# First attention on pairs of heads: two row halves for the scores, two column halves for the V products, PSUM banks split by use

## The chip, the cores and the metric

The kernel runs on one core of a Trainium2 chip. A core has five engines that work side by side and wait for each other by semaphores: TensorE (PE in the profile; its weight loads are PEld) multiplies into PSUM, VectorE (DVE) and ScalarE (ACT) read and write PSUM and SBUF, GpSimd (POOL) works on SBUF only, SyncE (SP) issues most transfers. PSUM has eight banks of 512 float32 columns on 128 partitions. The metric is the device time of one execution in microseconds, less is better.

## What is computed

Two transformer blocks in a row on one sequence of 1024 tokens, width 1024, all float32. Only the attention of the first block changes. It has 16 heads of 64, keys and values come out of a latent of 128, each query looks at the keys that an index score selected (at most 256, causal), and a bias by distance is added:

```python
q_lat = jnp.einsum("bshd,hdc->bshc", q, w_uk)
logits = jnp.einsum("bqhc,bqkc->bhqk", qb, c_sel) * scale
logits = logits + jnp.moveaxis(rel_bias[t5_bucket(dist)], -1, 1)
logits = jnp.where((dist >= 0)[:, None], logits, -jnp.inf)
p = jax.nn.softmax(logits, axis=-1)
out = jnp.einsum("bhqk,bqkc->bqhc", p, c_sel)
att = jnp.einsum("bshc,hdc->bshd", att_lat, w_uv)
```

The kernel doesn't gather. It makes keys (`ukT` times the latent) and values of all heads, scores each block of 128 queries against all keys up to its own, and adds a mask that is huge at keys not selected.

## The kernel before

The program is one sequence of phases, each engine with its own instruction stream. The first attention lies between the projections of the first block (queries, z, gates) and the convolution channels `("xc", j)` of its state-space part, in which TensorE multiplies without a pause. Later stages (state-space scan, feed-forward, the second block's attention in parts "m", "d" and "e") aren't touched, but for counts in their waits. In part "d", the differential one, scores use 32 rows of the array, and successive maps lie in different row groups and different banks.

**Units.** A unit is one head h and one block i of 128 queries; it has nk = i + 1 blocks of keys, 128 units in all, head by head. Per head TensorE first makes `("kk", h)`, the head's keys written twice, on both halves of the partitions (float32, `uk_twice` prepared by GpSimd). ScalarE (L1391, L1392) and VectorE (`stack_lows`, L1681) then split keys and queries into a high and a low part of float32r, stacked on the 128 rows so that two single-pass products (high keys, low keys) give a score of float32 quality. The step s of the loop does S(s), the scores of unit s; T(s-4), the transposes of its probabilities, up to four blocks of 128 x 128 in one bank; and every fourth unit, six steps late, a V product of 512 queries, whose 128 output rows are those of the pair of heads and of which one half is kept.

**Per unit** VectorE subtracts the bias from the last 256 columns in PSUM (L1681), takes mask and maximum in one custom instruction that writes the probability buffer and frees the bank (L1832), and two steps later inverts the sum (L1840) and scales the row (L1842). ScalarE does the exponential with its sum (L1402), copies the transposes of an older unit out of PSUM (L1292), and copies V products. So the order on TensorE is S, keys of the next head, T, V product; on ScalarE exponential first, then copies.

**Buffers.** Five probability buffers (`probs1`), and PSUM banks in rotation: `bank(name, n)` takes the next n banks round the eight, and a producer waits (`vacated`) until the last user of the bank has been emptied (`written`, `empty`). `full` and `completed` are the other direction.

Weight tiles `("x", j)` of the next stage come into the place of v; the first four loads wait for V products of the attention, GpSimd splits three of them inside the loop and the others after it (`split_weights`, a cast L1175 and a subtraction L1177). The split of hidden tile k (`high_part` on ScalarE, L1295, `low_part` on VectorE) is done inside the loop too (`split_at1`).

## Time and profile before

| | us |
|---|---|
| median of 3 runs (3573.50 to 3575.41) | 3574.91 |
| the profiled execution, its own time | 3577.13 |
| its span in the trace | 3575.2 |
| PE busy | 3283.7 |
| DVE busy | 1841.7 |
| ACT busy | 971.4 |
| POOL busy | 901.1 |

The mean granted clock of TensorE in it is 0.943 of 2.4 GHz. Busy times are unions of the instructions' spans; a matmul's span holds its passage through the array, so a busy PE is not one at its peak. Differences are to be taken from the profiled execution's own time.

### The profile page before, as it was taken

To read this page: it belongs to the slowest core of one execution; us is meant where nothing else is said; L and a number is where in the kernel's file an instruction comes from. 1 tells how busy PE (TensorE), PEld (TensorE's weight loads), DVE (VectorE), ACT (ScalarE), POOL (GpSimd) and SP (SyncE) were. 2 spreads that over 40 slices of the span, in tenths; PEclk is the share of its full clock that TensorE was granted. 3 is DMA by queue.
4 is the path that set the end of the run, shared out by engine and by line. 5 is a ranking of instruction groups with operands and counts; after the bars stand their busy time and mean duration, and the time that the engine had idled before them with its cause. 6 is when DMAs were issued, how large, how long until landed. Compare 5 with 4: busy or idle time off the path is not lost.

```text
span 3575.2 us, 36793 instructions
## 1 busy us (share of the span) xinstructions
PE 3283.7 (92%) x14026; PEld 2485.9 (70%) x14026; DVE 1841.7 (52%) x3008; ACT 971.4 (27%) x1810; POOL 901.1 (25%) x566
## 2 busy tenths in 40 slices
PE   7999999878779998989999999998997998899898
PEld 4577788555557886668887788887866886555467
DVE  1599991566664447871331544443334326756551
ACT  2420111355552003560001100001214114654340
POOL 0132332000002324653332433332233352100002
PEclk9899999898989999999999999999998999998679
DMA  8012332100001110112332111112112110000012
GB/s 207 12 48 66 91 103 93 60 18 8 17 18 42 48 41 34 44 48 95 102 133 89 36 52 49 47 48 100 61 53 78 48 47 15 1 1 12 0 50 81
DMA packets 185861, 196.37 MB, mean 55 GB/s; under 512 B 12257, under 2 KB 152029, under 8 KB 184029
## 3 DMA queue, kind: packets, MB, share of 16 engines
q1 hardware_dynamic: 170669, 142.08, 13.6%
q10 hardware_dynamic: 15024, 51.98, 3.9%
q8 instruction: 114, 1.87, 0.2%
q14 instruction: 54, 0.44, 0.0%
HBM read 153.15 MB, written 40.89 MB: 54 GB/s over the span
## 4 chain that ended last, share of the span: by engine, by line
PE 69%; DVE 9%; issue 9%; ACT 4%; POOL 4%; DMA 2%; DVEq 2%; POOLq 1%; ACTq 1%; SPq 0%
PE psum L625 66%; PE psum L629 3%; DVE arena L1681 3%; DVE arena L1684 2%; DVE rounded L1681 1%; ACT arena L1292 1%; POOL stat L1166 1%; POOL arena L1220 1%; DVE arena L1832 1%; DMA arena<-z_d 1%; POOL rounded L1177 1%; ACT arena L1402 1%; POOL arena L1237 1%; DVE arena L2207 1%; ACTq L1298 0%
## 5 line engine op out<-in xcount | busy, mean ns | idle before, releaser
L625 PE MATMUL psum<-rounded,rounded 128*128 128x512 f32 (+2 forms) x9504 | 2200.6, 392 | 85.1 <-DVE rounded L1681 44.8
L625 PEld LDWEIGHTS psum<-rounded,rounded 128*128 128x128 f32 x9504 | 1799.7, 191 | 458.0 <-issue 89.0
L625 PE MATMUL psum<-arena 128*128 128x512 f32 (+15 forms) x2450 | 778.9, 494 | 38.3 <-ACT arena L1292 15.5
L1175 POOL CAST rounded<-arena 128x1024 fp32r<-128x1024 f32 (+1 forms) x190 | 205.9, 1084 | 1738.2 <-DMA arena<-in_w_in 826.3
L625 PEld LDWEIGHTS psum<-arena 128*128 128x128 f32 (+4 forms) x2450 | 408.2, 205 | 334.2 <-issue 269.1
L1292 ACT ACTIVATE arena<-psum 128x512 f32<-128x512 f32 (+9 forms) x572 | 307.2, 566 | 754.4 <-PE psum L625 707.3
L1177 POOL TENSOR_TENSOR rounded<-arena,rounded 128x1024 fp32r<-128x1024 f32 (+1 forms) x190 | 466.6, 2456 | 28.2 <-issue 1.3
L629 PE MATMUL psum<-ident,arena 128*128 128x128 f32 (+1 forms) x1816 | 303.6, 313 | 150.4 <-ACT arena L1292 48.7
L629 PEld LDWEIGHTS psum<-ident,arena 128*128 128x128 f32 (+1 forms) x1816 | 242.6, 159 | 239.9 <-issue 92.0
L1681 DVE TENSOR_TENSOR arena<-arena,psum 128x512 f32<-128x512 f32 (+1 forms) x176 | 125.8, 733 | 355.2 <-PE psum L625 335.4
L1681 DVE TENSOR_TENSOR rounded<-arena,rounded 128x1024 fp32r<-128x1024 f32 (+1 forms) x132 | 198.2, 1532 | 210.8 <-ACT rounded L1295 210.2
L1295 ACT ACTIVATE rounded<-arena 128x1024 fp32r<-128x1024 f32 x116 | 117.1, 1051 | 389.9 <-PE psum L625 182.9
L1166 POOL TENSOR_TENSOR stat<-stat,neghalf 128x1 f32<-128x1 f32 (+4 forms) x65 | 97.1, 1502 | 484.6 <-DVE stat L1689 484.6
L1684 DVE SCALAR_TENSOR_TENSOR arena<-psum,cols,arena 128x1023 f32<-128x1023 f32 (+1 forms) x160 | 205.0, 1281 | 10.7 <-issue 0.4
L1992 DVE TENSOR_SCALAR arena<-psum,cols 128x1024 f32<-128x1024 f32 x44 | 59.1, 1344 | 271.6 <-PE psum L625 271.6
L1762 DVE MATCH_REPLACE8 arena<-arena 128x384 f32<-128x384 f32 (+2 forms) x192 | 165.8, 876 | 0.0
L2207 DVE CUSTOM_DVE_ANT_0 arena<-psum,strip 128x256 f32<-128x256 f32 (+7 forms) x128 | 95.8, 754 | 128.1 <-PE psum L625 127.1
L1759 DVE MAX8 arena<-arena 128x8 f32<-128x384 f32 (+2 forms) x192 | 155.5, 879 | 10.6 <-issue 10.6
L1681 DVE TENSOR_TENSOR arena<-arena 128x1024 f32<-128x1024 f32 (+3 forms) x114 | 85.1, 764 | 131.1 <-ACT arena L1292 124.3
L1402 ACT ACTIVATE arena<-arena,negmax 128x128 f32<-128x128 f32 (+7 forms) x128 | 99.1, 774 | 172.7 <-DVE negmax L1832 172.1
L1517 ACT ACTIVATE arena<-arena 128x1024 f32<-128x1024 f32 x22 | 23.4, 1062 | 450.2 <-DVE arena L1684 450.2
L1651 ACT ACTIVATE arena<-arena,negmax 128x256 f32<-128x256 f32 (+7 forms) x128 | 99.1, 774 | 166.6 <-DVE negmax L2207 165.6
(137 smaller groups left out, 1505.0 us busy)
## 6 DMA issues: line engine op xcount, KB each, us to landing
arena<-in_w_in SPq DMA_DIRECT2D x84, 512.0 KB, 3.8
arena<-in_w_ffn_up SPq DMA_DIRECT2D x44, 512.0 KB, 3.8
arena<-in_w_ffn_down SPq DMA_DIRECT2D x22, 512.0 KB, 3.6
z_d<-arena ACTq DMA_DIRECT2D x32, 256.0 KB, 3.0
gate_d<-arena ACTq DMA_DIRECT2D x16, 512.0 KB, 3.9
arena<-in_w_ssm_out SPq DMA_DIRECT2D x16, 512.0 KB, 4.0
arena<-z_d SPq DMA_DIRECT2D x8, 1024.0 KB, 4.8
arena<-gate_d ACTq DMA_DIRECT2D x16, 512.0 KB, 3.3
```

Of the source, the lines that this page charges most:

```text
L625: return pe.matmul(out, lhsT, rhs, start=start, stop=stop)
L629: return pe.transpose(out, src, ident[0:n, 0:n])
L1166: pool.tensor_tensor(out=v, in0=v, in1=neghalf[:, 0:1].broadcast_to(list(v.shape)), op=ALU.pow).then_inc(rstd_ready, 1)
L1175: pool.tensor_copy(high_part, raw)
L1177: pool.tensor_tensor(out=low_part, in0=raw, in1=high_part.bitcast(F32), op=ALU.subtract).then_inc(weights_split, 1)
L1292: act.activation(out, src, func, scale=scale).then_inc(empty(name), 1)
L1402: act.activation(p, p, ACT.Exp, scale=-1.0, bias=negmax[:, s % 4:s % 4 + 1], accum_out=rsum[:, s % 8:s % 8 + 1]).then_inc(exp_ready, 1)
L1681: return dve.tensor_tensor(out=out, in0=a, in1=b, op=op)
L1684: return dve.scalar_tensor_tensor(out=out, in0=a, scalar=scalar, in1=b, op0=op0, op1=op1)
L1759: dve.max(top8[:, n, :], sc)
L1762: dve.match_replace(sc, top8[:, n, :], sc, TAKEN)
L2207: dve.tensor_tensor_reduce(out=probs2[probs_slot(s)][:, 0:w], in0=psum_of(name)[:, 0:w], in1=u["mask"], scale=1.0, scalar=3e38, op0=ALU.ad ...
```

## The change

The unit becomes one block of queries of a pair of heads j: 64 units. All keys of all heads are made before the loop as plain float32 (`kT`, two heads on the two halves of the partitions), together with v. The scores of the two heads are float32 products with 64 rows each, issued in turn: head 0 on rows 0 to 63, head 1 on rows 64 to 127, into different banks. With up to four blocks of keys a pair's scores take two banks (0 and 1, or 2 and 3, in turn); with more they take banks 0 to 3. Transposes go round banks 4 to 6, V products have bank 7. A V product is now 256 queries wide, comes after every second unit, and puts head 0 on output partitions 0 to 63 and head 1 on 64 to 127 (64 weight columns each). The lags are three steps for transposes and four for V products, TensorE's order in a step is T, V product, S, and ScalarE copies transposes ahead of its exponentials. There are three pairs of probability buffers. The bias is subtracted for both heads in one instruction, the sums are inverted in one, VectorE scales the even head's row and GpSimd the odd one's. The bias is held for two pairs, and ScalarE issues the load of the next. The stacking and its splits are gone. Of the weight tiles, one is split inside the loop.

The diff, with most removed lines cut (they stand in the kernel above):

```diff
-            b = turn[0] if turn[0] + n <= 8 else 0
+        def bank(name, n=1, place=None):
+            b = place if place is not None else turn[0] if turn[0] + n <= 8 else 0
...
-            w_cols(("x", j), w_in, 0, 8, O_X + P * j, P, ("PV", "a", 4 * j + 3, 1) if j < 4 else 0, True)
+            w_cols(("x", j), w_in, 0, 8, O_X + P * j, P, ("PV", "a", 2 * j + 1, 3) if j < 4 else 0, True)
...
-        biasT = at(31.3125, HEADS, 256)
-        ukT, uvT = at(35.3125, D), at(36.3125, D)
+        bias_pair = [at(31.3125 + 0.5 * n, 2, 256) for n in range(2)]
+        ukT, uvT = at(35.5, D), at(36.5, D)
...
+        kT, v = at(16, KT, S), at(41, KT, S)
...
-        probs1 = [at(off, S) for off in (25, 26, 27, 28, 39.9375)]
-        PT_STEP = 384
-        pT1 = (22, 36.3125)
-        kshi, kslo = [[rounded(16 + 2 * n + m) for n in range(2)] for m in range(2)]
-        qstack = [rounded(20 + n) for n in range(2)]
-        uk_twice = [at(23.625 + 0.125 * n, P) for n in range(2)]
-        def pT1_columns(u, b):
-            d = b - 4 * (u["i"] // 4)
-            start = (2048 + d * PT_STEP if u["i"] >= 4 else d * PT_STEP) if d >= 0 else b * 512
-            return pT1[u["i"] // 4] + start / Kf
+        probs1 = [[at(off, S) for off in offs] for offs in ((24, 25), (26, 27), (28, 32.5))]
+        pT1 = [[33.5 + 1.5 * m for m in range(2)], [36.5 + 2 * m for m in range(2)]]
...
+                units1.append(dict(
+                    i=i, nk=i + 1, j=j, q=[qT[64 * m:64 * m + 64, j, i * P:(i + 1) * P] for m in range(2)],
+                    k=[kT[64 * m:64 * m + 64, j, :] for m in range(2)],
...
+        T_LAG1, PV_LAG1 = 3, 4
         STEPS1 = N1 + PV_LAG1 + 1
...
+        summed_at1 = {n + PV_LAG1: n for n, u in enumerate(units1) if u["i"] % 2}
+        split_at1 = {TT * j + TT - 1 + PV_LAG1 + 5: j for j in range(KT - 1)}
+        def pT1_at(u, m, b):
+            return pT1[u["i"] // 2 % 2][m] + b * 256 / Kf
+        def scores_bank(n):
+            return (0, 4) if units1[n]["nk"] > 4 else (2 * (n % 2), 2)
+        def scores_of(n):
+            return psum_of(("S", n)).rearrange("p (m k) -> p m k", m=2)
...
@@ -789,58 +791,55 @@
             pe.wait_ge(phase_done, 4 * 1)
...
+            for j in range(8):
                 for half in range(2):
...
+                    out = bank(("kT", j, half))
+                    pe.wait_ge(*vacated(("kT", j, half)))
+                    mm(out, ukT[:, j * P:(j + 1) * P], ckvT[:, half * 512:half * 512 + 512]).then_inc(full(("kT", j, half)), 1)
+                for half in range(2):
+                    out = bank(("v", j, half))
+                    pe.wait_ge(*vacated(("v", j, half)))
+                    mm(out, ckvT[:, j * P:(j + 1) * P], uvT[:, half * 512:half * 512 + 512]).then_inc(full(("v", j, half)), 1)
+            turns = 0
             for s in range(STEPS1):
+                if 0 <= s - T_LAG1 < N1:
+                    n = s - T_LAG1
+                    u = units1[n]
+                    for m in range(2):
+                        probs = probs1[n % 3][m]
+                        pe.wait_ge(odd_ready if m else even_ready, n + 1)
+                        for grp in range(last_group(u) + 1):
+                            four(("T", n, m, grp), [probs[:, b * P:(b + 1) * P] for b in range(4 * grp, min(4 * grp + 4, u["nk"]))],
+                                 4 + turns % 3)
+                            turns += 1
+                if s in summed_at1:
+                    n = summed_at1[s]
+                    u = units1[n]
+                    name = "PV", "a", u["j"], u["i"] // 2
+                    pe.wait_ge(*written(("T", n, 1, last_group(u))))
+                    if n == 1:
+                        pe.wait_ge(*written(("v", TT - 1, 1)))
+                    out = bank(name, 1, 7)
+                    pe.wait_ge(*vacated(name))
+                    for b in range(u["nk"]):
+                        lo = P if b == u["i"] else 0
+                        for m in range(2):
+                            last = mm(out[64 * m:64 * m + 64, lo:256], v[:, u["j"], b * P + 64 * m:b * P + 64 * m + 64],
+                                      at(pT1_at(u, m, b) + lo / Kf, 256 - lo), b == 0, b == u["i"])
+                    last.then_inc(full(name), 1)
                 if s < N1:
                     u, name = units1[s], ("S", s)
                     if u["i"] == 0:
...
+                        pe.wait_ge(*written(("kT", u["j"], 1)))
+                    place, n = scores_bank(s)
+                    bank(name, n, place)
+                    for k in range(n):
+                        pe.wait_ge(*vacated(name, k))
+                    out = scores_of(s)
                     for lo, hi in chunks(u["nk"] * P):
...
+                        for m in range(2):
+                            last = mm(out[:, m, lo:hi], u["q"][m], u["k"][m][:, lo:hi])
                     last.then_inc(full(name), 1)
             end_phase(pe)
...
@@ -1199,15 +1198,14 @@
             split_weights(*[("gate", g, j) for g in range(2) for j in range(KT)])
             end_phase(pool)
             pool.wait_ge(phase_done, 4 * 1)
-            for h in range(HEADS):
-                if h >= 2:
-                    pool.wait_ge(*completed(("kk", h - 2)))
-                pool.tensor_copy(uk_twice[h % 2].rearrange("p (a b) -> p a b", b=HD),
-                                 ukT[:, h * HD:(h + 1) * HD].unsqueeze(1).broadcast_to([P, 2, HD])).then_inc(uk_doubled, 1)
-                if h in (6, 10, 14):
-                    split_weights(("x", h // 4 - 1))
+            for n in range(N1):
+                if n == N1 - TT:
+                    split_weights(("x", 0))
+                p, c = probs1[n % 3][1][:, 0:units1[n]["nk"] * P], 2 * n + 1
+                pool.wait_ge(sum_inverted, n + 1)
+                pool.tensor_scalar(p, p, rinv[:, c % 8:c % 8 + 1], None, ALU.mult).then_inc(odd_ready, 1)
             end_phase(pool)
-            split_weights(*[("x", j) for j in range(3, XT)])
+            split_weights(*[("x", j) for j in range(1, XT)])
             end_phase(pool)
             pool.wait_ge(phase_done, 4 * 3)
...
@@ -1384,44 +1382,45 @@
             end_phase(act)
             act.wait_ge(phase_done, 4 * 1)
...
+            for j in range(8):
+                for half in range(2):
+                    copy(kT[:, j, half * 512:half * 512 + 512], ("kT", j, half))
             for s in range(STEPS1):
...
+                if 0 <= s - T_LAG1 < N1:
+                    n = s - T_LAG1
+                    u = units1[n]
+                    if n >= 4:
+                        before_it = units1[n - 4 + n % 2]
+                        act.wait_ge(*completed(("PV", "a", before_it["j"], before_it["i"] // 2)))
+                    here = slice((u["i"] % 2) * P, (u["i"] % 2 + 1) * P)
+                    for m in range(2):
+                        for grp in range(last_group(u) + 1):
+                            name = ("T", n, m, grp)
+                            w = min(4, u["nk"] - 4 * grp)
+                            copy(at(pT1_at(u, m, 4 * grp), 4, 256)[:, 0:w, here], name,
+                                 psum_of(name)[:, 0:w * P].rearrange("p (a b) -> p a b", b=P))
                 if s < N1:
                     u = units1[s]
...
+                    w = u["nk"] * P
+                    for m in range(2):
+                        c = 2 * s + m
+                        if m == 0:
+                            act.wait_ge(maximum1, s + 1)
+                        else:
+                            act.wait_ge(*written(("S", s)))
+                        p = probs1[s % 3][m][:, 0:w]
+                        act.activation(p, p, ACT.Exp, scale=-1.0, bias=negmax[:, c % 4:c % 4 + 1],
+                                       accum_out=rsum[:, c % 8:c % 8 + 1]).then_inc(exp_ready, 1)
+                    if u["i"] == 1 and 1 <= u["j"] < KT - 1:
+                        act.dma_start(bias_pair[(u["j"] + 1) % 2], bias_rows(u["j"] + 1)).then_inc(bias_in, 16)
                 if s - 1 in summed_at1:
                     u = units1[summed_at1[s - 1]]
...
+                    name = "PV", "a", u["j"], u["i"] // 2
+                    copy(attT[:, u["j"], 256 * (u["i"] // 2):256 * (u["i"] // 2) + 256], name, psum_of(name)[:, 0:256])
+                    if u["i"] == TT - 1:
                         act.wait_ge(*written(name))
...
+                        act.dma_start(attT_d[:, u["j"] * S:(u["j"] + 1) * S], attT[:, u["j"], :]).then_inc(attT_out, 16)
                 if s in split_at1:
                     k = split_at1[s]
                     act.wait_ge(attT_out, 16 * (k + 1))
...
@@ -1798,48 +1797,39 @@
             end_phase(dve)
             dve.wait_ge(phase_done, 4 * 1)
...
             for tt in range(TT):
                 for half in range(2):
                     dve.wait_ge(*completed(("v", tt, half)))
                     dve.tensor_copy(v[:, 4 * half:4 * half + 4, tt * P:(tt + 1) * P],
                                     psum_of(("v", tt, half)).rearrange("p (a b) -> p a b", b=P)).then_inc(empty(("v", tt, half)), 1)
...
             for s in range(STEPS1):
...
                 if s < N1:
                     u, name = units1[s], ("S", s)
                     w = u["nk"] * P
                     dve.wait_ge(*completed(name))
...
+                    if u["i"] == 0:
+                        dve.wait_ge(bias_in, 16 * max(2, u["j"] + 1))
+                    out = scores_of(s)
                     lo = max(0, w - 256)
...
+                    tt_(out[:, :, lo:w], out[:, :, lo:w], bias_pair[u["j"] % 2][:, :, 256 - (w - lo):256], ALU.subtract)
+                if 1 <= s <= N1:
+                    c = 2 * (s - 1)
+                    dve.wait_ge(exp_ready, c + 2)
+                    dve.reciprocal(rinv[:, c % 8:c % 8 + 2], rsum[:, c % 8:c % 8 + 2]).then_inc(sum_inverted, 1)
                     dve.drain()
...
+                    p = probs1[(s - 1) % 3][0][:, 0:units1[s - 1]["nk"] * P]
+                    dve.tensor_scalar(p, p, rinv[:, c % 8:c % 8 + 1], None, ALU.mult).then_inc(even_ready, 1)
+                if s < N1:
                     dve.drain()
...
+                    for m in range(2):
+                        c = 2 * s + m
+                        if s >= 3:
+                            dve.wait_ge(*completed(("T", s - 3, m, last_group(units1[s - 3]))))
+                        ins = dve.tensor_tensor_reduce(
+                            out=probs1[s % 3][m][:, 0:w], in0=out[:, m, 0:w], in1=u["mask"], scale=1.0, scalar=3e38,
+                            op0=ALU.add, op1=ALU.min, accum_out=negmax[:, c % 4:c % 4 + 1])
+                        ins.then_inc(maximum1 if m == 0 else empty(name), 1)
                 if s in split_at1:
                     k = split_at1[s]
                     low_part(("hB", k), hBlo[k], hT[:, k, :], hBhi[k])
...
```

## Rows read from the trace of the kernel before

**Rows 1.** The page: shares of the chain that ended last, and its costliest group.

```profile
PE 69%; DVE 9%; issue 9%; ACT 4%; POOL 4%; DMA 2%; DVEq 2%; POOLq 1%; ACTq 1%; SPq 0%
...
L625 PE MATMUL psum<-rounded,rounded 128*128 128x512 f32 (+2 forms) x9504 | 2200.6, 392 | 85.1 <-DVE rounded L1681 44.8
```

**Rows 2.** Windows (us, busy PE, PEld, DVE, ACT, POOL, PEclk): loop, two heads, m, d.

```profile
667.50:1096.60 429.10, 334.27 (x1399) 228.10 (x1398) 270.43 (x678) 236.85 (x516) 15.28 (x19) 0.90 0.04 13
...
823.80:875.90 52.10, 41.20 (x173) 28.60 (x171) 31.62 (x80) 28.67 (x62) 0.59 (x2) 0.87 0.03 11
3100.00:3260.00 160.00, 151.13 (x639) 91.41 (x637) 89.59 (x257) 85.42 (x211) 0.00 (x0) 1.00 0.02 4
3260.00:3420.00 160.00, 145.10 (x422) 76.36 (x422) 97.52 (x214) 68.00 (x165) 10.07 (x5) 0.65 0.01 4
```

**Rows 3.** Chain of waits inside the loop, in order of time: start, us, what.

```profile
1067.26 0.71 ACT arena L1402 x2
1067.97 1.34 ACT arena L1292 x3
```

**Rows 4.** Timeline: first products, two of their weight loads, transposes, next stage.

```profile
648.77 18.16 PE L625 MATMUL psum<-arena 128*128 128x512 f32 x36 [4.36 <-POOL arena L1205]
...
654.75 0.19 PEld L625 LDWEIGHTS psum<-arena 128*128 128x128 f32 x1 [0.24 <-issue]
655.18 0.19 PEld L625 LDWEIGHTS psum<-arena 128*128 128x128 f32 x1 [0.24 <-issue]
...
1030.85 0.60 PE L629 MATMUL psum<-ident,arena 128*128 128x128 f32 x4
...
1097.26 0.93 PE L625 MATMUL psum<-rounded,rounded 128*128 128x512 f32 x3 [0.37 <-issue]
```

**Rows 5.** Groups by form: 3399.8 to 3403.7 (part d), 3410.7 to 3438.8 (part e); granted clock.

```profile
L625 PE MATMUL psum<-arena 32*128 32x512 f32 x6 | 3.8, 1110 | 0.0
...
L625 PE MATMUL psum<-scan,arena 64*128 64x256 f32 x56 | 21.7, 630 | 0.0
...
3399.90:3403.70 3.80, 3.80 (x10) 1.28 (x10) 2.66 (x5) 2.09 (x5) 0.00 (x0) 0.50 0.00 0
```

**Rows 6.** Groups by form, 640 to 1100: busy us, mean ns, idle before.

```profile
L1292 ACT ACTIVATE arena<-psum 128x512 f32<-128x512 f32 x96 | 54.3, 583 | 2.6 <-PE psum L629 2.3
L1681 DVE TENSOR_TENSOR psum<-psum,arena 128x256 f32<-128x256 f32 x112 | 47.9, 427 | 84.7 <-PE psum L625 84.3
...
L1832 DVE CUSTOM_DVE_ANT_0 arena<-psum,arena 128x1024 f32<-128x1024 f32 x16 | 19.6, 1224 | 2.2 <-issue 0.5
...
L1402 ACT ACTIVATE arena<-arena,negmax 128x1024 f32<-128x1024 f32 x16 | 18.4, 1151 | 7.3 <-DVE negmax L1832 7.3
...
L1842 DVE TENSOR_SCALAR arena<-arena,rinv 128x1024 f32<-128x1024 f32 x16 | 12.1, 753 | 1.2
...
L1292 ACT ACTIVATE arena<-psum 128x256 f32<-128x256 f32 x32 | 11.8, 368 | 0.0
...
L1402 ACT ACTIVATE arena<-arena,negmax 128x128 f32<-128x128 f32 x16 | 6.4, 397 | 27.0 <-DVE negmax L1832 27.0
...
L1832 DVE CUSTOM_DVE_ANT_0 arena<-psum,strip 128x128 f32<-128x128 f32 x16 | 4.7, 291 | 1.8
L1681 DVE TENSOR_TENSOR psum<-psum,arena 128x128 f32<-128x128 f32 x16 | 4.6, 291 | 0.0
L1842 DVE TENSOR_SCALAR arena<-arena,rinv 128x128 f32<-128x128 f32 x16 | 4.6, 286 | 1.2
```

**Rows 7.** Timeline: GpSimd's work, and a scaling of VectorE beside it.

```profile
652.59 0.30 POOL L1205 COPY arena<-arena 128x128 f32<-128x128 f32 x1 [3.72 <-PE psum L625]
...
895.80 1.04 POOL L1175 CAST rounded<-arena 128x1024 fp32r<-128x1024 f32 x1 [43.68 <-DMA arena<-in_w_in]
...
896.99 2.36 POOL L1177 TENSOR_TENSOR rounded<-arena,rounded 128x1024 fp32r<-128x1024 f32 x1
...
897.03 2.73 DVE L1842 TENSOR_SCALAR arena<-arena,rinv 128x768 f32<-128x768 f32 x1
```

More of the change, by code:

```diff
@@ L629, in tr, with four @@
                 return pe.transpose(out, src, ident[0:n, 0:n])
[L631 to L633 removed]
+            def four(name, blocks, place=None):
+                out = bank(name, 1, place)
                 pe.wait_ge(*vacated(name))
```

135 lines of the change are left out of this document (12 added, 123 removed).

## Prediction

> **What bounds the kernel now.** I read the page first, then windows, groups by form, the chain of waits and the timeline. TensorE has 69% of the chain that ended last [rows 1], a mean over stages, so only the first attention counts here. It runs from its first product at 648.77 to the next stage's first at 1097.26, 448.5 us [rows 4]: 18.7 of prologue and 429 of 128 units [rows 2]. Two heads take about 52.1 us; in such a window TensorE is busy 41.2, VectorE 31.6, ScalarE 28.7, GpSimd 0.6. Nothing is saturated. The chain of waits [rows 3] walks exponential, copy, transposes, V products, scores, bias, maximum: a loop over four engines, loosened by five probability buffers and eight rotating banks. The change touches just that slack.
>
> **TensorE's work per pair.** A float32 product is two records, 0.43 us apart at 512 columns [rows 4], so 0.86. Old scores cost per head 4608 columns twice at 0.23 per 512 (2200.6 us over 9504, [rows 1]), 8.3 a pair; V products 4608 columns, 7.7 a head, 15.4 a pair; 72 transposes at about 0.11 ((0.60-0.27)/3, [rows 4]), 7.9; doubled keys 4 x 0.86 = 3.4: 35.0. After: float32 scores 7.7 a head, V products 7.7 a head, transposes as before; the key products move ahead of the loop.
>
> Do halves overlap? Scores of 32 rows do: six 512-column records of two units took 3.8 us at 1.2 GHz, where in line they need 6 x 0.86 = 5.1, even with nothing else in that time [rows 5]; 64-row products that stay in one half do not (56 in 21.7 us, 0.39 each at 256 columns). I take row halves as fully parallel: scores 7.7 a pair. No row has column halves; the bounds are 7.7 (parallel) and 15.4 (in line). I take 7.7, nearest to the row-half rows. New sum 23.3.
>
> The Trainium skill (TensorEngine Tiling (Array Packing), Theoretical Speedup) gives up to 2x for either half, and its PSUM Bottleneck section speaks against the change: tiling speeds up TensorE but not the emptying of PSUM. By the first alone the stage would lose 11.7 us a pair; by the second, little. This trace agrees with neither alone; the loop below decides.
>
> **The new loop.** With over 512 keys, S(s) of both heads fills banks 0 to 3, so TensorE can't start S(s) until VectorE's second maximum of s-1 has ended (call it D). Ahead of S(s) in TensorE's queue stand the transposes T(s-3) and the V product. T of a unit with over 512 keys has four groups in three banks: its last group waits for ScalarE's first copy, which stands behind both exponentials of s-1, the second of which starts at D. A V product waits for bank 7, and the previous one's copy stands behind the exponentials too. So what five buffers and eight banks kept apart becomes one ring.
>
> Durations from [rows 6], linear between widths 128 and 1024: exponential e 0.40 to 1.15 (+0.10 for its accumulator read), maximum m 0.29 to 1.22, scaling t 0.29 to 0.75, copies 0.58 (512) and 0.37 (256), split copy 1.01 (by the step between these), bias 0.43 for one block of each head and 0.70 for two (0.43 plus the same step twice). Handovers 0.05; a switch of shape, first weights and array tail 0.1 + 0.11 + 0.2 around a score group; halves parallel at 0.213 per 128 keys. After its scores VectorE needs bias + 0.17 (reciprocal) + t + 0.10 + 2m. D to D for keys 1 to 8 blocks, at 2.4 GHz:
> - 1: 0.05 + e 1.25 + copy 0.58 + 0.05, 2 transposes 0.22, S 0.62, VectorE 2.03 = 4.8
> - 2: e 0.5, V copy 0.37, split copy 1.01, copy 0.58, 0.1 = 2.6; 3 transposes 0.33, V product 2.35 + 0.15, S 0.83, VectorE 2.10 = 8.3
> - 3: 1.29, transposes 0.44, S 1.05, VectorE 2.44 = 5.2
> - 4: 1.18 (e and the V copy), V product 3.35, S 1.26, VectorE 2.77 = 8.55
> - 5: 0.05, S 1.47, VectorE 3.10 = 4.6
> - 6: 1.40 (as 4), V product 0.74, S 1.69, VectorE 3.44 = 7.3
> - 7: 0.05, S 1.90, VectorE 3.77 = 5.7
> - 8: 2.19, transpose 0.11, V product 1.64, S 2.11, VectorE 4.18 = 10.2
>
> Sum 54.8, against 52.1 measured, though TensorE streams 11.7 less.
>
> **The clock.** Of the 54.8, 17.3 us are TensorE streaming on the ring (scores 7.7, V 7.7, transposes 1.1, weights 0.8); they scale with the clock. Rows show the granted clock by stretch [rows 2]: 1.00 where TensorE was busy 151 of 160 us, 0.90 in this stage, 0.65 in the differential part, whose scores are also parallel row groups and whose engine waits between groups; the scores of [rows 5], in that part, ran at 1.2 GHz. The new loop streams 23.3 of 55 us, against 35.0 of 52 before, in clusters parted by waits of 3 to 5 us, so I take 0.65, its nearest row; 0.90 is the other bound. 17.3 x (1/0.65 - 1) = 9.3, a pair 64.1.
>
> **Edits off the ring.** GpSimd's scaling of the odd head costs 0.30 to 1.04 by the copy and cast rows [rows 7]; T(s) comes three units later, so at nothing, unless it takes VectorE's turn (rival 3). Bias loads of pairs 2 to 7 are issued by ScalarE a pair (60 us) ahead of use; hidden. Dropped: stacking, ScalarE 2.1 and VectorE 2.4 a head, which shortens no link above. Weight slots: GpSimd splits tile x0 before the last pair, x1 to x3 after its loop; 3.4 us each (1.04 + 2.36) against 10.9 of TensorE per tile (48 x 0.23), hidden. SP's order is unchanged; its gates come at the same pair ends.
>
> **The sum.** Prologue: 32 float32 products (16 keys, 16 v) x 0.86 = 27.5 + 2.5 for the slow start seen before (36 records in 18.16 where 15.5 were due, [rows 4]) = 30.0. First pair, without older transposes and V products: 35.0 + 4.3 of clock = 39.3. Seven pairs: 448.7. Tail: three lagged units of copies (2.2 each), the last two V products and their copies, 13, plus 4 of clock = 17. Total 535.0, +0.4 to the next stage. Against 448.5: +87. The profiled execution's own time is 3577.1 (span 3575.2, 1.9 around it), 2 above the median of the three runs shown; 3577 + 87 = 3664.
>
> **Rivals.** (1) The clock stays at 0.90: 17.3 x 0.11 = 1.9 a pair; 7 x 56.7 + 36 + 30 + 14 = 477, +29, 3606. For it: the old loop had waits too. Against: two thirds of its streaming. (2) Column halves don't overlap, the part of the change that would then do nothing: V products on the ring double, +7.7 a pair. With the clock of (1), which more streaming favours, 8 x 8.6 = 69 more, 3675; at 0.65, 8 x 11.8 = 94 more, 3758. I put it at 3710. (3) GpSimd goes first: both engines are released by the same reciprocal. In [rows 7] a scaling of 768 columns, 0.62 by the line through [rows 6], took 2.73 because a GpSimd instruction had begun 0.04 us earlier. If that happens each time, the ring gains GpSimd's 0.30 to 1.04, 5.4 a pair, 43 in all: 3707. The Trainium skill (SBUF — State Buffer, Who interferes with whom) has the rule: one shared port pair, held for a whole instruction by whichever engine starts first. (4) Faster: TensorE's queue still paces, as 69% of the chain would have it. That holds if VectorE finds the next scores ready whenever it ends, which four banks would allow only if TensorE's wait at D were short beside its backlog. Then 11.7 a pair comes off, 8 x 11.7 = 94, less 11.3 of prologue: 3494.
>
> **How the numbers follow.** Forecast 0.60; clock at 0.90 0.15; column halves in line 0.09; GpSimd first 0.09; TensorE paces 0.04; a ring looser than written, within 0.2% 0.03. About 0.2% is what a measurement of this kernel can tell from none. Slower holds 0.93, same 0.03, faster 0.04. Range: from the high-clock case's 3606, a little lower as its streaming may be shorter, 3600, to past rival 3 and part of 2, 3735.
>
> **What the profile will show.** Scores: records of the two heads starting within 0.02 us, a group of 1024 keys in about 2 us at 2.4 GHz. V products the same with 64 columns; if each starts only as the other half's ends, rival 2. ScalarE's copy, not VectorE, ending the waits of transposes; VectorE waiting on TensorE for over a third of the stage. Granted clock between 0.6 and 0.75. Two heads in 60 to 68 us. VectorE scalings of 0.29 to 0.75, or over 1 us for rival 3. The later stages unchanged. I would be wrong if the loop took under 52 us a pair: then a link of the ring isn't there, most likely the wait of the last transpose group for ScalarE.

## The result and the profile after

The changed kernel takes 3660.45 us (median of 4 runs, 3659.58 to 3661.46) where the kernel before takes 3574.73 in the same measurement (4 runs, 3573.5 to 3575.41). The ratio is 1.024, 95% interval 1.0223 to 1.0258: slower, by 86 us. The prediction was 3664.

The profiled execution took 3661.13 us, its span is 3659.4. Two lines of the page of the changed kernel, in the form of [rows 1]:

```profile
PE 68%; DVE 10%; issue 9%; ACT 4%; POOL 4%; DMA 2%; DVEq 1%; POOLq 1%; ACTq 1%; SPq 0%
...
L627 PE MATMUL psum<-rounded,rounded 128*128 128x512 f32 (+1 forms) x9120 | 2086.2, 391 | 61.4 <-DVE rounded L1680 44.7
```

The page hardly moves: one point of the chain went from PE to DVE. The loss shows only in the stage. Windows of the changed kernel (the columns of [rows 2]): prologue, loop with tail, two heads, and the scores of one unit.

```profile
650.80:681.70 30.90, 30.36 (x64) 13.04 (x64) 10.89 (x16) 10.84 (x17) 0.00 (x0) 0.91 0.33 136
681.70:1185.00 503.30, 316.28 (x1600) 189.04 (x1600) 182.39 (x456) 194.67 (x487) 140.41 (x70) 0.74 0.04 14
...
938.00:1004.00 66.00, 41.23 (x206) 24.29 (x204) 23.00 (x57) 24.48 (x61) 15.88 (x8) 0.71 0.07 21
...
959.90:963.20 3.30, 3.25 (x8) 1.26 (x8) 0.00 (x0) 1.86 (x4) 0.00 (x0) 0.50 0.00 0
```

From its first product at 650.80 to the next stage's at 1185.06 the stage takes 534.3 us where it took 448.5 [rows 4]: 86 more, so all of the loss is here. A pair takes 64.3 us. In 66 us VectorE and ScalarE are busy 23.0 and 24.5, less than [rows 2] show for 52 us: they didn't become the bound, they wait. So does TensorE, at a lower clock, 0.74 against 0.90.

Who waits for whom, by groups by form between 640 and 1190 of the changed kernel:

```profile
L631 PE MATMUL psum<-ident,arena 128*128 128x128 f32 x576 | 109.7, 340 | 101.2 <-ACT arena L1290 100.5 <-DVE arena L1822 0.5 <-POOL arena L1206 0.2
L627 PE MATMUL psum<-arena 128*64 128x256 f32 x512 | 97.7, 547 | 45.2 <-ACT arena L1290 45.2
...
L627 PE MATMUL psum<-arena 64*128 64x512 f32 x192 | 68.8, 811 | 39.2 <-DVE negmax L1829 39.2
...
L1680 DVE TENSOR_TENSOR psum<-psum,arena 128x512 f32<-128x512 f32 x56 | 39.2, 700 | 256.9 <-PE psum L627 256.9
...
L1206 POOL TENSOR_SCALAR arena<-arena,rinv 128x1024 f32<-128x1024 f32 x8 | 27.1, 3381 | 30.6 <-DVE rinv L1819 30.6
```

TensorE's transposes wait 101 us and its V products 45, both for a copy by ScalarE (L1290), its scores 39 for VectorE's maximum. VectorE's first instruction of a unit, the subtraction of the bias, waits 257 us for the scores in the units of two and more key blocks (281 with those of one block); the subtractions of before waited 84 [rows 6]. These waits are the sides of one ring.

The chain of waits of the changed kernel through two links of it, the units of 7 and 8 key blocks (start, us, what):

```profile
959.95 3.37 PE psum L627 x8
963.34 0.70 DVE psum L1680
964.20 0.62 DVE arena L1822
964.95 1.09 DVE arena L1829
966.09 1.04 ACT arena L1413
967.12 1.12 ACT arena L1413 x2
968.24 0.76 ACT arena L1290 x2
969.05 0.48 PE psum L631
969.52 5.57 PE psum L627 x24
975.12 0.70 DVE psum L1680
```

Read downward: scores, bias, scaling, maximum, both exponentials, ScalarE's copy, one transpose, then V product and scores together, bias again. TensorE stood still for 4.59 us before that one transpose, and all its V product came after it.

### The profile page after: what moved, and what is told of

Read it like the earlier page. It is cut to its first block, busy times and chain, and to the rows that moved or that the text cites. A ratio compares the mean times of both kernels' runs of the same rounds, so it can differ in the third digit from the quotient of the medians.

```text
span 3659.4 us, 36918 instructions
## 1 busy us (share of the span) xinstructions
PE 3273.9 (89%) x14250; PEld 2448.8 (67%) x14250; DVE 1750.3 (48%) x2784; ACT 936.5 (26%) x1794; POOL 1027.6 (28%) x614
## 3 DMA queue, kind: packets, MB, share of 16 engines
q8 instruction: 115, 1.88, 0.2%
## 4 chain that ended last, share of the span: by engine, by line
PE 68%; DVE 10%; issue 9%; ACT 4%; POOL 4%; DMA 2%; DVEq 1%; POOLq 1%; ACTq 1%; SPq 0%
PE psum L627 65%; PE psum L631 3%; DVE arena L1680 3%; ACT arena L1413 2%; DVE arena L1683 2%; DVE arena L1829 1%; POOL stat L1165 1%; DVE rounded L1680 1%; POOL arena L1218 1%; ACT arena L1290 1%; DVE psum L1680 1%; DMA arena<-z_d 1%; POOL rounded L1176 1%; DVE arena L1822 1%; POOL arena L1235 1%
## 5 line engine op out<-in xcount | busy, mean ns | idle before, releaser
L627 PE MATMUL psum<-rounded,rounded 128*128 128x512 f32 (+1 forms) x9120 | 2086.2, 391 | 61.4 <-DVE rounded L1680 44.7
L627 PEld LDWEIGHTS psum<-rounded,rounded 128*128 128x128 f32 x9120 | 1723.9, 189 | 423.3 <-issue 61.4
L627 PE MATMUL psum<-arena 128*128 128x512 f32 (+12 forms) x3058 | 830.2, 513 | 115.7 <-ACT arena L1290 53.3
L627 PEld LDWEIGHTS psum<-arena 128*128 128x128 f32 (+5 forms) x3058 | 433.2, 207 | 424.4 <-issue 345.8
L1290 ACT ACTIVATE arena<-psum 128x512 f32<-128x512 f32 (+8 forms) x588 | 305.4, 557 | 782.2 <-PE psum L627 730.3
L631 PE MATMUL psum<-ident,arena 128*128 128x128 f32 (+1 forms) x1816 | 311.6, 323 | 191.3 <-ACT arena L1290 100.8
L1680 DVE TENSOR_TENSOR rounded<-arena,rounded 128x1024 fp32r<-128x1024 f32 x116 | 178.4, 1573 | 210.5 <-ACT rounded L1293 210.4
L1206 POOL TENSOR_SCALAR arena<-arena,rinv 128x128 f32<-128x128 f32 (+3 forms) x64 | 129.4, 2023 | 431.7 <-DVE rinv L1819 431.7
L1680 DVE TENSOR_TENSOR psum<-psum,arena 128x512 f32<-128x512 f32 (+1 forms) x64 | 42.6, 666 | 280.5 <-PE psum L627 280.5
```

Of the source, the lines that this page charges most:

```text
L627: return pe.matmul(out, lhsT, rhs, start=start, stop=stop)
L631: return pe.transpose(out, src, ident[0:n, 0:n])
L1206: pool.tensor_scalar(p, p, rinv[:, c % 8:c % 8 + 1], None, ALU.mult).then_inc(odd_ready, 1)
L1290: act.activation(out, src, func, scale=scale).then_inc(empty(name), 1)
L1680: return dve.tensor_tensor(out=out, in0=a, in1=b, op=op)
```

## The experiments

Each changes the changed kernel, unless it says otherwise. "Link" is the time from the end of the second maximum of one unit to that of the next; eight links make a pair. Means are over pairs 2 to 8. The changed kernel's links, for 1 to 8 key blocks, are 5.3, 9.9, 5.3, 10.1, 5.0, 9.4, 7.1 and 12.2, in all 64.3. The kernel before was measured again with every group of runs and took 3569 to 3575 us (medians), so a difference of two medians below can carry some 6 us that no edit made; the links, taken from traces, show what an edit did to the loop.

**Scores first.** Is it the order on TensorE that closes the ring?

```diff
             for s in range(STEPS1):
+                if s < N1:
+                    u, name = units1[s], ("S", s)
+                    ...
                 if 0 <= s - T_LAG1 < N1:
                     n = s - T_LAG1
                     ...
                 if s in summed_at1:
                     n = summed_at1[s]
                     ...
-                if s < N1:
-                    u, name = units1[s], ("S", s)
-                    ...
```

> Changed kernel, but in each step of TensorE's loop the scores of this pair of maxima are issued ahead of the transposes and the V product of earlier blocks, instead of behind them. Theory (order): the stage's loop is a ring in which the scores wait behind the last transpose group, and that group behind ScalarE's copies and exponentials. With the scores first that link goes; what is left from one second maximum to the next is, for 5 to 8 key blocks, scores + subtraction + scaling + two maxima (4.6, 5.2, 5.9, 6.7 us) and for 1 to 4 blocks VectorE's own work (about 3.4 us each): some 36 to 42 us per pair of heads instead of 64.3, so 3660 - 8 x 22 to 28 = 3435 to 3485 us. Rival (only moved): the maximum still waits for the transposes of three steps back, which now start later; the wait moves from TensorE to VectorE, 58 to 64 us per pair, 3610 to 3660 us.

Measured: 3496.57 us, ratio to the kernel before 0.9784 (0.9761 to 0.9807). The links fall to 3.0, 5.2, 3.8, 3.5, 6.1, 6.1, 6.2, 7.7, in all 41.6, and the granted clock between 681 and 1006 is 0.88. Groups by form of this kernel, 640 to 1190:

```profile
L631 PE MATMUL psum<-ident,arena 128*128 128x128 f32 x576 | 89.6, 298 | 11.7 <-ACT arena L1290 10.9
...
L627 PE MATMUL psum<-arena 128*64 128x256 f32 x512 | 64.4, 394 | 7.7 <-ACT arena L1290 7.7
...
L1680 DVE TENSOR_TENSOR psum<-psum,arena 128x512 f32<-128x512 f32 x56 | 39.1, 698 | 106.4 <-PE psum L627 106.3
```

The transposes' wait went from 101 to 12 us, that of the V products from 45 to 8 and VectorE's for scores from 257 to 106, without one instruction less. The rival (the wait only moves) falls. The total is 12 us above the range I gave: 22.7 us a pair came off, as expected, but over seven pairs; in the first, which starts without older transposes, hardly anything could.

**V copy early.** ScalarE copies a V product at the head of the next step.

```diff
             for s in range(STEPS1):
+                if s - 1 in summed_at1:
+                    u = units1[summed_at1[s - 1]]
+                    name = "PV", "a", u["j"], u["i"] // 2
+                    copy(attT[:, u["j"], 256 * (u["i"] // 2):256 * (u["i"] // 2) + 256], name, psum_of(name)[:, 0:256])
...
                 if 0 <= s - T_LAG1 < N1:
...
-                if s - 1 in summed_at1:
-                    ...
```

> Changed kernel, but ScalarE copies a V product at the head of the step after it instead of behind that step's exponentials. Theory: TensorE's next V product waits for bank 7 in the steps of 4 and 6 key blocks, about 1.2 us each, and that wait lies in the ring: 2.4 us per pair less, 8 x 2.4 = 19 us, 3641 us. Rival: the copy (0.4 us, four per pair) now stands ahead of the copies of the transposes, which are in the ring themselves, and takes 1.6 us per pair back: 3654 us or no change.

Measured: 3613.85 us, ratio 1.0099 (1.0079 to 1.012): 47 us less than the changed kernel, not 19. The links of 4 and 6 blocks fell from 10.1 to 6.4 and from 9.4 to 5.3, and a pair takes 56.6 us. Over seven pairs that is 54 us; in the profiled execution the stages behind the loop took 7 us more, which the edit doesn't explain. I had priced the wait alone. With bank 7 free TensorE does the V product while it would wait for the maximum anyway, and the product leaves the ring with the wait, wholly at 6 blocks, in part at 4. Timeline of TensorE in this kernel:

```profile
974.05 2.00 PE L627 MATMUL psum<-arena 64*128 64x512 f32 x8 [2.44 <-DVE negmax L1829]
...
977.45 1.13 PE L627 MATMUL psum<-arena 128*64 128x256 f32 x8
979.48 1.56 PE L627 MATMUL psum<-arena 64*128 64x512 f32 x8 [0.90 <-DVE negmax L1829]
```

At 977.45 the small V product of the 6-block link runs in the shadow, and the scores behind it wait only for the maximum.

**VectorE scales both heads.** GpSimd scales nothing; this tests rival 3, and whether VectorE's time is in the ring.

```diff
-                pool.tensor_scalar(p, p, rinv[:, c % 8:c % 8 + 1], None, ALU.mult).then_inc(odd_ready, 1)
...
+                    for m, ready in enumerate((even_ready, odd_ready)):
+                        p = probs1[(s - 1) % 3][m][:, 0:units1[s - 1]["nk"] * P]
+                        dve.tensor_scalar(p, p, rinv[:, (c + m) % 8:(c + m) % 8 + 1], None, ALU.mult).then_inc(ready, 1)
```

> Changed kernel, but the odd head's scaling is done by VectorE behind the even head's, and GpSimd scales nothing. Theory (GpSimd's 0.68 to 3.38 us scalings lie off the ring and take nothing from VectorE): the second scaling of 0.29 to 0.75 us enters the ring in every step, 4.2 us per pair, 8 x 4.2 = +33 us, 3694 us. Rival (GpSimd's scaling is late, or takes VectorE's time): odd transposes wait for GpSimd, which this edit ends; no change or faster, 3661 us or less.

Measured: 3693.76 us, ratio 1.033 (1.0306 to 1.0353), 33 us more, 4.4 a pair. The rival (no change or faster) falls, and GpSimd took next to nothing from the ring.

**V products head by head.** Do the column halves run side by side because of the order of issue?

```diff
-                    for b in range(u["nk"]):
-                        lo = P if b == u["i"] else 0
-                        for m in range(2):
+                    for m in range(2):
+                        for b in range(u["nk"]):
+                            lo = P if b == u["i"] else 0
```

> Changed kernel, but of a V product first all key blocks of the even head are multiplied (columns 0 to 63 of the array), then all of the odd head, instead of in turn. Theory (halves run beside each other only when neighbours in the queue are in different halves): V products take twice their 12.2 us per pair, and those of 6 and 8 blocks, and partly the others, lie in the ring: +6 to +12 us per pair, less what the clock gives back, 3700 to 3755 us. Rival (the order of issue does not matter): 3661 us.

Measured: 3716.04 us, ratio 1.0395 (1.0369 to 1.0421). Windows of this kernel over one V product of 8 blocks, 16 records of the even head issued ahead of 16 of the odd:

```profile
955.90:961.10 5.20, 5.13 (x12) 2.82 (x13) 0.00 (x0) 0.25 (x2) 0.00 (x0) 0.50 0.00 0
961.10:964.78 3.68, 3.68 (x21) 2.39 (x19) 0.00 (x0) 0.00 (x0) 0.00 (x0) 0.91 0.00 0
```

Twelve records pass alone. Then the odd head starts, with four records of the even head still to come, and its own last twelve are alone again.

**Scores head by head.** The same edit in the scores' loops (`for m` outside `for lo, hi`), which matters for 5 to 8 key blocks.

> Changed kernel, but the scores of 5 to 8 key blocks (two products per head) are issued head by head, even low, even high, odd low, odd high, instead of in turn. Theory (products start in the order of issue, and only a neighbour in the queue on the other row half runs beside one): the even head's second product still runs beside the odd head's first, so each such unit takes 512 columns longer, 0.85 us at 2.4 GHz and 1.15 us at the 0.74 of this stage, 3.4 to 4.6 us per pair in the ring, 8 x that = 27 to 37 us, 3688 to 3698 us. Rival A (no overlap at all without strict turns): the four units lose their whole second head, 5.5 to 7.5 us per pair, 3705 to 3721 us. Rival B (order does not matter): 3661 us.

Measured: 3665.95 us, ratio 1.0261 (1.024 to 1.0283), within 0.2% of the changed kernel, and a pair takes 64.3 us in both. My theory that only neighbours overlap fell. Of a unit of 7 blocks, in the window that answers to the last one of the changed kernel above:

```profile
958.70:962.03 3.33, 3.27 (x8) 1.30 (x8) 0.00 (x0) 1.88 (x4) 0.00 (x0) 0.51 0.00 0
```

Eight records in 3.3 us in either order. The odd head's first record starts with the even head's, though four records stand between.

**V products in fours.** Four key blocks of the even head, four of the odd, and so on, with the theory mended to "four records ahead are allowed".

```diff
+                    for m, b in [(m, b) for b0 in range(0, u["nk"], 4) for m in range(2) for b in range(b0, min(b0 + 4, u["nk"]))]:
```

> Changed kernel, but V products are issued four key blocks of the even head, four of the odd head, and so on. Theory (a product can start beside one on the other half while at most two products, four records, are ahead of it in the queue, as the two runs in line showed: scores in line cost nothing, V in line showed the odd head starting with four records left): sums of 2 blocks lose nothing, those of 4, 6 and 8 blocks two products each, six per pair of 0.43 us at 2.4 GHz, 0.58 us at 0.74: 2.6 to 3.5 us per pair, 8 x that = 21 to 28 us, 3682 to 3689 us. Rival A (the halves look further ahead): 3661 us. Rival B (neighbours only): as in line, 3716 us.

Measured: 3693.95 us, ratio 1.035 (1.0331 to 1.0369); 3.8 us a pair more, slightly above the 2.6 to 3.5 (and 3694 us above the 3682 to 3689), and far from both rivals. Windows of this kernel over a V product of 8 blocks, and the stretch behind:

```profile
948.50:950.23 1.73, 1.72 (x4) 0.95 (x5) 0.00 (x0) 0.19 (x2) 0.00 (x0) 0.50 0.00 0
950.23:953.90 3.67, 3.67 (x21) 2.47 (x21) 0.00 (x0) 0.00 (x0) 0.00 (x0) 0.59 0.00 0
```

Four records alone, then both halves; the odd head's last four are alone again.

**Filler for the clock.** Products that compute nothing, into the bank that the next transposes overwrite, where TensorE waits anyway.

```diff
+                if warm is not None:
+                    mm(out[:, 0:512], ident[:, :], warm)
...
+                                 kT[:, u["j"], 0:512] if (m, grp) in ((0, 0), (0, 1)) else None)
```

> Changed kernel with work added that computes nothing: one float32 product of 512 columns into the bank of the first transpose group of every unit, and into that of the second group of the units with 5 to 8 key blocks, ahead of the transposes that overwrite it: 12 products of 0.85 us per pair at a place where TensorE otherwise waits. Theory (clock): the granted clock of the stage rises from 0.74 to 0.85 or more, the streaming in the ring shortens, the loop takes 60 to 62 us per pair instead of 64.3, 3625 to 3645 us although work was added. Rival (the added work is in the ring and the clock is not what costs): up to +10 us per pair, 3661 to 3745 us.

Measured: 3637.87 us, ratio 1.0175 (1.0153 to 1.0197): 23 us faster with 96 products more. From 690 to 1130 the granted clock is 0.84, in the changed kernel 0.73, and a pair takes 60.9.

**More filler.** Twenty products a pair: besides those twelve, one ahead of the odd head's transposes of small units, and one just ahead of the scores of each large one.

```diff
+                if s < N1 and units1[s]["nk"] > 4 and turns:
+                    b, count = owner[4 + turns % 3]
+                    pe.wait_ge(evacuated[b], count + 1)
+                    mm(psum[:, b, :], ident[:, :], kT[:, units1[s]["j"], 0:512])
```

> Changed kernel with 20 products of 512 columns per pair that compute nothing: the 12 of the first filler, one more ahead of the odd head's transposes of the units of 1 to 4 key blocks, and one ahead of the scores of the units of 5 to 8. Theory (loop = a + b / granted clock; 64.27 us at 0.73 and 60.88 us at 0.84 give b = 18.8 and a = 38.5): if the clock reaches 1.00 the loop takes 57.3 us per pair, 3661 - 56 = 3605 us, and at 0.95 58.3 us, 3613 us. Rival (more filler enters the ring, as 8 x 0.85 us per pair more of it can): 3638 us as with the first filler, to 3690 us.

Measured: 3627.99 us, ratio 1.0153 (1.0133 to 1.0173); clock 0.94, 59.3 us a pair. The 3605 to 3613 was missed, and the links tell where: those of 1 to 5 blocks are 4.7, 8.4, 5.3, 8.6, 4.8, at what full clock should give, but 6 and 8 still take 9.8 and 12.0. Timeline of TensorE in this kernel in a link of 8 blocks:

```profile
946.33 0.33 PE L631 MATMUL psum<-ident,arena 128*128 128x128 f32 x1 [2.85 <-ACT arena L1297]
946.59 2.87 PE L627 MATMUL psum<-arena 128*64 128x256 f32 x16
949.38 1.64 PE L627 MATMUL psum<-arena,ident 128*128 128x512 f32 x2
950.95 1.99 PE L627 MATMUL psum<-arena 64*128 64x512 f32 x8
```

The filler at 949.38 stands between the V product and the scores with no wait around it, so here up to 1.6 us of it went into the ring; the 6-block link has the same order (2.0 us, from 930.62 to 932.62). In these runs filler paid only in front of a wait.

**Scores first and V copy early together.**

> Scores first in TensorE's step (3497 us) and ScalarE's early copy of the V products together. Theory: with the scores first TensorE waits only 6.5 us in the whole stage for bank 7, so the early copy has at most that to give, and it puts 1.6 us per pair ahead of the copies of transposes, which pace nothing now: 3488 to 3497 us. Rival (the two edits add up, as the early copy gave 47 us alone): 3450 us.

Measured: 3490.3 us, ratio 0.9765 (0.9748 to 0.9782), 6 us less than with the scores first alone, about as much as the measurements differ among themselves; the trace has 40.3 us a pair for 41.6. The 3450 of two edits that add up is far off: they remove the same wait, that of the V products for ScalarE's copy, which the scores first alone had taken from 45 to 8 us.

**Scaling ahead of the subtraction, on both orders.** For 5 to 8 key blocks VectorE scales the unit before while the scores are still being made:

```diff
+                ahead = s < N1 and units1[s]["nk"] > 4
+                if ahead:
+                    scale_before(s)
                 if s < N1:
                     u, name = units1[s], ("S", s)
                     w = u["nk"] * P
                     dve.wait_ge(*completed(name))
...
-                if 1 <= s <= N1:
-                    c = 2 * (s - 1)
...
+                if not ahead:
+                    scale_before(s)
```

With both earlier edits:

> Scores first and early copy of the V products, and for units of 5 to 8 key blocks VectorE's reciprocal and scaling for the unit before stand ahead of the bias subtraction, in the 3 us in which VectorE waits for the scores, instead of behind it. Theory (in those links the ring is scores, subtraction, scaling, two maxima): 1.2, 1.3, 1.4 and 1.5 us less, 5.4 us per pair, 8 x 5.4 = 43 us less than with the scores first alone, about 3450 us. Rival (the exponentials end too late, or ScalarE's copies pace the loop then): 3485 us or no gain.

Measured: 3458.26 us, ratio 0.9685 (0.9666 to 0.9703), 8 us above the 3450 expected. It is the fastest version, level with the same one with filler (below). A pair takes 36.7 us. The chain of waits of this kernel through the link of 7 blocks (start, us, what):

```profile
841.89 1.79 PE psum L627 x8
...
843.71 0.70 DVE psum L1680
...
844.52 1.09 DVE arena L1835
...
845.62 1.00 DVE arena L1835
...
846.88 3.65 PE psum L627 x8
```

The link now holds scores, bias and two maxima, and nothing of ScalarE. On the changed kernel's own order:

> Changed kernel, and only VectorE's order is altered: for units of 5 to 8 key blocks the reciprocal and the scaling for the unit before stand ahead of the bias subtraction. Theory (in these links of the ring the scaling stands between the scores and the maxima, and the exponentials have long ended): 1.2, 1.3, 1.4 and 1.5 us less, 5.4 us per pair, 8 x 5.4 = 43 us, 3618 us; granted clock a little higher. Rival (the scaling is not in the ring of the changed kernel, where transposes and ScalarE's copies pace): 3661 us. Rival (earlier scalings also free the transposes sooner): below 3600 us.

Measured: 3635.42 us, ratio 1.0191 (1.017 to 1.0212), 25 us less; the scaling is in the ring, but my 43 us was too much. Between the end of the subtraction and the first maximum the changed kernel spends 0.78 us at 5 blocks (947.48 to 948.26) and 0.91 at 7 (964.04 to 964.95), where the new order spends 0.11 (844.41 to 844.52 in the version with all three edits): some 0.75 a link, 3.0 a pair, 24 us. The trace has 3.8 a pair; where the other 0.8 comes from isn't shown. I had counted a scaling of the unit's own width and more gaps than there are.

**Filler in the version with all three edits.** One product that computes nothing at the end of TensorE's step, ahead of each unit of 5 to 8 key blocks.

```diff
+                if s + 1 < N1 and units1[s + 1]["nk"] > 4 and turns:
+                    b, count = owner[4 + turns % 3]
+                    pe.wait_ge(evacuated[b], count + 1)
+                    mm(psum[:, b, :], ident[:, :], kT[:, units1[s]["j"], 0:512])
```

> The version with scores first, early copy and scaling ahead (3458 us), with one float32 product of 512 columns that computes nothing at the end of TensorE's step ahead of each unit of 5 to 8 key blocks, where TensorE waits 0.8 to 3.4 us for the second maximum. Theory (the scores behind that wait run at the lower clock level, 2.64 and 3.65 us where full clock gives 1.1 to 1.8 us): about 1 us less for some of the four units, 2 to 3 us per pair, 3434 to 3442 us. Rival (the clock there does not follow the filled wait): 3458 us or up to 10 us more.

Measured: 3457.26 us, ratio 0.9681 (0.9662 to 0.97): no gain, and the 3434 to 3442 was missed. Windows of both kernels, without and with filler:

```profile
681.00:966.00 285.00, 231.29 (x1491) 138.65 (x1490) 182.65 (x445) 186.32 (x464) 130.56 (x65) 0.91 0.08 25
```

```profile
681.00:961.00 280.00, 243.39 (x1563) 139.64 (x1563) 184.98 (x453) 187.73 (x470) 130.51 (x65) 0.99 0.08 25
```

The clock followed, 0.91 to 0.99, and a pair took 35.7 instead of 36.7, 9 us less between the first and the last maximum in the trace (680.3 to 966.2 against 684.6 to 961.7). The rest of that execution took 10 us more, in stages that the edit doesn't touch: 4 of them ahead of the stage (its first product at 651.91, without filler at 647.94), 6 behind it. Over the traces of the changed kernel and its twelve variants the stretch behind the last maximum lasts 2487 to 2496 us, though no edit touches it, so 6 us are within what executions differ by. What the filler is worth here isn't settled.

## Why the prediction was right

**The ring.** Its mechanism is what the runs show. The rows of waits name the links as written, and putting the scores first, which takes transposes, copies and exponentials out of them, gives back 164 us. This also says where TensorE's saving of 11.7 us a pair had gone: its queue as a whole didn't pace (busy 41.2 of 66 us), and only the part of its work that lies on the ring counted. Two fixed terms of the links stood in the prediction without a row, 0.05 for a handover and 0.41 around each group of scores; the group of 7 blocks at 959.95 bears the second out, with 3.39 us to the bias at half clock, of which 2.98 is streaming. Which part of the change closed the ring, the split of the banks or three pairs of probability buffers for five, isn't shown: no run gave it back a bank or a buffer.

**The terms.**

| | predicted | measured |
|---|---|---|
| prologue | 30.0 | 31.2 |
| first pair | 39.3 | 38.4 |
| seven pairs | 448.7 | 449.9 |
| tail | 17 | 14.8 |
| stage | 535.0 | 534.3 |

The measured stage is cut at the first scores (682.0) and at the last maxima of the first and the eighth pair (720.4 and 1170.3). No term is off by more than 2.2 us, and their errors partly cancel. Of the 3.5 us between 3664 and 3660.45, 2.4 are in the start: the prediction added its 87 to 3577.1, the time of the profiled execution, where the median of before is 3574.73.

A mean pair splits in three the same way: from TensorE's last pause to the bias 30.5 us (forecast 29.6, 20.3 at full clock and 9.3 for the clock), from the bias to the second maximum 23.5 (23.8), and the copies, exponentials and handovers ahead of them 10.3 (10.7).

**The links.** The forecast at full clock was 4.8, 8.3, 5.2, 8.55, 4.6, 7.3, 5.7, 10.2. The run with most filler gives the first five within 0.25 and the seventh within 0.1 (5.8). The link of 6 in the changed kernel is 9.4 us in the mean. The one that ends at 959.7 has 9.9: 1.44 to the V product (forecast 1.40), 4.45 of streaming at half clock (2.43 at full), and 3.97 for VectorE's part (forecast 3.44), in which a GpSimd scaling got ahead and cost about 0.6. That link and the 8-block one are long by the clock.

**The clock.** I took 0.65 and forecast 0.6 to 0.75. The stage has 0.74, but that is a mean, and the ring's own streaming doesn't run at it: 64.3 less 54.8 is 9.5 us on 17.3, an effective 0.65, if 54.8 is taken as exact. The granted clock itself says the same: over the stretches from TensorE's last pause to the bias it is 0.50, 0.67, 0.98, 0.74, 0.80, 0.50, 0.56 and 0.62 for the links of 1 to 8 blocks (pairs 2 to 8), 0.65 over all of them. It is low just behind the waits: the scores at 959.95 ran at 0.50, one of the two levels (1.2 GHz), and the 8-block link has 6.07 us from its transpose to the end of its scores (969.05 to 975.12) where 3.86 was due at full clock (granted clock 0.63). So the term came out as sized. That 0.65 was a choice, though, of the nearest row, a stage's mean of another part: "the clock of the stage", 0.74, would have been the wrong row to take, and that the two agree to the second digit is in part luck. Filler shows that it is a cause: with more work at 0.84 the loop is 3.4 us a pair shorter. Rival 1 at 0.90 would have needed such work.

**The halves.** I took column halves as parallel without a row for it. They are: in the changed kernel the records of the V product at 951.27 start in pairs at most 0.04 us apart, each pair of 256 columns 0.43 us behind the last at half clock, as single records do, and 56 us are lost when they are issued head by head. Rival 2 falls. Its price was low: 46 us were predicted for halves that never overlap, and the 56 were measured with 16 of each head's 40 records a pair still beside the other's. Scaled by records (40 for 24) a full loss would be some 93 us, an estimate, near the 94 that the prediction had for this case at a clock of 0.65.

**GpSimd first.** The scaling on GpSimd takes 0.68 us at 128 columns and 3.38 at 1024 (L1206), two to three times the 0.30 to 1.04 that I read off a copy and a cast. That term was wrong, and nothing followed from it: T(s) comes three units later, and TensorE waited 0.2 us for it in the whole stage. VectorE's scalings kept their 0.29 to 0.75, in 63 of 64 cases, although both are released by the same reciprocal. From the timeline of the changed kernel:

```profile
956.58 1.88 POOL L1206 TENSOR_SCALAR arena<-arena,rinv 128x640 f32<-128x640 f32 x1 [7.11 <-DVE rinv L1819]
956.93 0.78 DVE L1822 TENSOR_SCALAR arena<-arena,rinv 128x640 f32<-128x640 f32 x1 [0.45 <-issue]
...
964.20 2.61 POOL L1206 TENSOR_SCALAR arena<-arena,rinv 128x768 f32<-128x768 f32 x1 [5.73 <-DVE rinv L1819]
964.20 0.62 DVE L1822 TENSOR_SCALAR arena<-arena,rinv 128x768 f32<-128x768 f32 x1
```

Started at the same instant, VectorE isn't slowed, and GpSimd is: 640 columns take it 2.22 us then, 1.88 in the one case that it began first (956.58). In that case VectorE started 0.35 late and took 0.78 (the other widths give 0.55), and the mean of this form (0.58 over 8) says that it happened once. By the rule cited in the prediction (the Trainium skill, SBUF — State Buffer, Who interferes with whom), whoever starts first holds the shared ports for its whole instruction. The trace agrees where the two start level and VectorE goes ahead. It doesn't agree in the one case that GpSimd began first: VectorE ended 0.58 late, 0.75 before GpSimd's 1.88 was over (GpSimd's spans are rough), where in [rows 7] VectorE ended only 0.41 after GpSimd's 2.36 were over.

**TensorE paces.** Rival 4 priced what the work saved is worth, 3494 us, and its condition was not met in the change as made. With the scores first the kernel takes 3497, but that the numbers are near is a coincidence: TensorE still waits 67 us for the maximum there, so its own queue doesn't pace that version either.

## What to carry to other kernels

When work is saved on the busiest engine, first write down what each queue holds ahead of the instruction that the slowest handover waits for; if that list leads back to the handover itself, it is a ring, and its length, not the saving, is the new time. A change that also takes away buffers or banks is the place to look for one (no run here varied their number). Issue the work that starts the next round ahead of the work that only finishes old rounds: here that order is worth 164 us, nearly twice what the change lost. A wait's price is the wait plus all work behind it that could have run in another wait's shadow, and TensorE's clock on the ring is to be read in the windows right behind the waits, not as a stage's mean.

## What the runs showed of the hardware

- Column halves (64 output partitions each, all 128 rows) with float32 products run side by side, as row halves do. Strict turns aren't needed: a product started beside one on the other half with four records (two float32 products) of that half ahead of it in the queue, and head by head the first head's first twelve records ran alone, 0.43 us each at half clock. So products don't always start in the order of issue: head by head, the second head's first record started at 961.116, ahead of the first head's last three (961.537 and later), which were issued before it.
- GpSimd's scaling by a column of scalars takes 3.38 us for 1024 float32 columns, 0.68 for 128, 3.0 ns a column, each beside a scaling of the same width that VectorE started at the same instant; VectorE takes 0.75 at 1024. Part of it is GpSimd's wait for VectorE: where GpSimd began first, 640 columns took 1.88 for 2.22, and where VectorE had long ended (967.96 in the version with scores first and early copy), 128 took 0.60.
- Products that compute nothing, put into waits, raised the granted clock between 690 and 1130 from 0.73 to 0.84 and 0.94, and the kernel took 23 and 32 us less. In the version with all three edits they raised it from 0.91 to 0.99, and the kernel's time stayed the same.
